# Attention jobs reordered, scores in stacked float32r instead of float32, and two stage offsets changed

**Profiler page.** How to read it: one execution, slowest core, us unless ns; L and a number is a source line. 1 busy time by engine, 2 the same in 40 slices (tenths; PEclk the granted TensorE clock), 3 DMA queues, 4 the chain that set the end, 5 groups by cost and what they waited for, 6 DMA issues and landing times. The chain is left out here.

```text
span 3537.6 us, 49455 instructions
## 1 busy us (share of the span) xinstructions
PE 3309.0 (94%) x17307; PEld 2818.3 (80%) x17307; DVE 2517.5 (71%) x5039; ACT 1197.5 (34%) x2314; POOL 1740.9 (49%) x1038
## 2 busy tenths in 40 slices
PE   4999978889989997999999799999999999999997
PEld 3888856777768887988888678888888888888885
DVE  4111046663259998988888688888888888888888
ACT  3112135551232222766776422222222222222222
POOL 2991000003215433111111277777777878777886
PEclk8999989999989998999999899999999999999998
DMA  5443210013322222666666788888888888888886
GB/s 192 128 132 107 77 49 19 12 54 102 121 89 76 78 71 99 207 249 252 244 234 241 259 267 259 276 268 268 256 273 271 266 258 275 269 265 259 275 261 206
DMA packets 406649, 668.76 MB, mean 189 GB/s; under 512 B 217936, under 2 KB 269208, under 8 KB 403616
## 3 DMA queue, kind: packets, MB, share of 16 engines
q1 hardware_dynamic: 325472, 371.35, 32.6%
q0 software_dynamic: 78656, 286.30, 24.5%
q10 hardware_dynamic: 2304, 8.39, 0.6%
HBM read 567.35 MB, written 97.55 MB: 188 GB/s over the span
## 5 line engine op out<-in xcount | busy, mean ns | idle before, releaser
L2165 PE MATMUL psum<-e_u_hi,e_w_hi 128*128 128x512 f32 x1536 | 600.3, 391 | 21.1 <-POOL e_w_lo L2389 14.3
L2166 PE MATMUL psum<-e_u_lo,e_w_hi 128*128 128x512 f32 x1536 | 599.8, 390 | 0.0
L2167 PE MATMUL psum<-e_u_hi,e_w_lo 128*128 128x512 f32 x1536 | 599.0, 390 | 0.0
L2271 DVE SCALAR_TENSOR_TENSOR acc<-e_row,e_row_weights,acc 128x1024 f32<-128x1024 f32 x256 | 483.9, 1890 | 20.3 <-DMA e_row<-in_expert_up,rows_of 11.2
L2255 DVE TENSOR_TENSOR acc<-acc,psum 128x512 f32<-128x512 f32 x508 | 336.8, 680 | 159.5 <-PE psum L2167 156.0
L2396 POOL TENSOR_TENSOR e_u_lo<-e_up,e_u_hi 128x1024 fp32r<-128x1024 f32 x128 | 383.2, 2994 | 45.0 <-ACT e_u_hi L2195 43.9
L2383 POOL DMA_INDIRECT e_row<-in_expert_up,rows_of x256 | 336.1, 1313 | 64.6 <-issue 52.8
L2165 PEld LDWEIGHTS psum<-e_u_hi,e_w_hi 128*128 128x128 f32 x1536 | 289.6, 189 | 80.7 <-POOL e_w_lo L2389 14.5
L2195 ACT ACTIVATE e_u_hi<-e_up 128x1024 fp32r<-128x1024 f32 x128 | 135.9, 1062 | 634.3 <-DMA e_up<-in_expert_up 415.3
L1865 POOL DMA_INDIRECT g_row<-in_expert_down,rows_of x96 | 110.8, 1154 | 484.8 <-DVE g_row L1836 467.7
L2167 PEld LDWEIGHTS psum<-e_u_hi,e_w_lo 128*128 128x128 f32 x1536 | 289.4, 188 | 60.6
(11 more groups left out here) (281 smaller groups left out, 7825.1 us busy)
## 6 DMA issues: line engine op xcount, KB each, us to landing
e_up<-in_expert_up SPq DMA_DIRECT2D x128, 512.0 KB
e_table<-gate_table SPq DMA_DIRECT2D x128, 384.0 KB
gate_table<-g_table SPq DMA_DIRECT2D x11, 4096.0 KB, 14.9
e_left<-gelus_ahead SPq DMA_DIRECT2D x76, 384.0 KB
e_left<-in_expert_downT SPq DMA_DIRECT2D x51, 512.0 KB
ga_downT<-in_expert_downT SPq DMA_DIRECT2D x49, 512.0 KB
gelus_ahead<-ga_gelu SPq DMA_DIRECT2D x48, 384.0 KB
pw_raw<-in_w_in SPq DMA_DIRECT2D x34, 512.0 KB
```

The costliest lines, as they stand in the source:

```text
L2165: nc.tensor.matmul(to, W_hi[:, q, rows], U_hi[:, q, cols], start=c == mine[0], stop=False)
L2166: nc.tensor.matmul(to, W_hi[:, q, rows], U_lo[:, q, cols], start=False, stop=False)
L2167: mm = nc.tensor.matmul(to, W_lo[:, q, rows], U_hi[:, q, cols], start=False, stop=c == mine[-1])
L2271: nc.vector.scalar_tensor_tensor(out=mine, in0=ring[r][:], scalar=weights[:, k:k + 1], in1=mine, op0=ALU.mult, op1=ALU.add).then_inc(r_use ...
```

**Timings so far.**

| what | us |
|---|---|
| time, median of 3 (3543.44 to 3546.12) | 3544.52 |
| the profiled execution's own time | 3539.33 |
| its span | 3537.6 |
| first score matmul starts | 487.7 |
| last score matmul starts | 771.7 |
| last division starts | 776.1 |
| TensorE busy in the span | 3309.0 (94%) |
| VectorE busy | 2517.5 (71%) |
| ScalarE busy | 1197.5 (34%) |
| GpSimd busy | 1740.9 (49%) |

**Reference program.**

```python
# A: causal window of 128, two key/value heads, relative bias, a sink per head
logits = einsum('bnqhgd,bnkhd->bnhgqk', q, kb) * (HEAD_DIM ** -0.5)   # a block sees itself and the one before
logits = logits + bias[None, None]
logits = where(valid, logits, NEG)
p = softmax(concatenate([logits, sink], -1), -1)[..., :-1]
o = einsum('bnhgqk,bnkhd->bnqhgd', p, vb)
...
# B: full causal attention with forget sums F
s = einsum('bqhd,bkhd->bhqk', qi, k) * (HEAD_DIM ** -0.5)
s = s + Fi[..., :, None] - F[:, :, None, :]
s = where(kpos <= qpos, s, NEG)
p = softmax(s, axis=-1)
return einsum('bhqk,bkhd->bqhd', p, v)
```

**Patch.** The jobs of a pair now alternate between a full and a banded one, and the full rows go long, short, long, short (7, 0, 6, 1, ...). Head by head: 16 jobs of the even head, then 16 of the odd. Queries and keys are split into a float32r high part and the rest. A head's 64-row parts are stacked in 128 rows: the key tile holds the high part in one half and the rest in the other, and the query's high part (and, in a second tile, its rest) stands in both halves, so two float32r matmuls replace one float32 matmul. ScalarE makes the high parts, GpSimd the rests (VectorE for the window keys), and DMAs carry each half to the other partitions. The mask matmul is float32r as well. The exponential runs two jobs ahead instead of three; a job's division comes one job later, ahead of the copy. The bands are read where they lie and not copied. The device loop over the pairs is written out four times.

```diff
@@ -547,6 +547,72 @@
                 mm.then_inc(summed, 1)
 
 
+def half(par):
+    return slice(par * HD, (par + 1) * HD)
+
+
+def fox_high(nc, act, t, p, par):
+
+    c = p + 6
+    if par == 0:
+        if not isinstance(p, int):
+            hold(act, t)
+        nc.scalar.activation(t.qkvT[:, c], t.qkvT[:, c], ACT.Copy, scale=SCALE).then_inc(t.f_scaled, 1)
+        act.wait_ge(t.f_scaled, p + 1)
+    if not isinstance(p, int):
+        hold(act, t)
+    nc.scalar.activation(t.qh[0][par][half(par)], t.qkvT[half(par), c], ACT.Copy).then_inc(t.f_hi, 1)
+    nc.scalar.activation(t.kk[par][half(par)], t.qkvT[half(par), p + 10], ACT.Copy).then_inc(t.f_hi, 1)
+
+
+def fox_low(nc, pool, t, p, par):
+
+    pool.wait_ge(t.f_hi, p * 4 + (2 * par + 1))
+    if not isinstance(p, int):
+        hold(pool, t)
+    nc.gpsimd.tensor_tensor(t.ql[0][par][half(par)], t.qkvT[half(par), p + 6],
+                            t.qh[0][par][half(par)].bitcast(F32), ALU.subtract).then_inc(t.f_lo, 1)
+    pool.wait_ge(t.f_hi, p * 4 + (2 * par + 2))
+    if not isinstance(p, int):
+        hold(pool, t)
+    key = t.qkvT[half(par), p + 10]
+    nc.gpsimd.tensor_tensor(key.bitcast(F32R), key, t.kk[par][half(par)].bitcast(F32), ALU.subtract) \
+        .then_inc(t.f_lo, 1)
+
+
+def fox_pair(sp, t, p, par):
+
+    sp.wait_ge(t.f_hi, p * 4 + (2 * par + 1))
+    sp.dma_start(t.qh[0][par][half(1 - par)].bitcast(F32), t.qh[0][par][half(par)].bitcast(F32)).then_inc(t.f_landed[par], 16)
+    sp.wait_ge(t.f_lo, p * 4 + (2 * par + 1))
+    sp.dma_start(t.ql[0][par][half(1 - par)].bitcast(F32), t.ql[0][par][half(par)].bitcast(F32)).then_inc(t.f_landed[par], 16)
+    sp.wait_ge(t.f_lo, p * 4 + (2 * par + 2))
+    sp.dma_start(t.kk[par][half(1 - par)].bitcast(F32), t.qkvT[half(par), p + 10]).then_inc(t.f_landed[par], 16)
+
+
+def window_high(nc, act, t, i, par):
+
+    if par == 0:
+        nc.scalar.activation(t.qkvT[:, i], t.qkvT[:, i], ACT.Copy, scale=SCALE).then_inc(t.w_scaled, 1)
+        act.wait_ge(t.w_scaled, i + 1)
+    nc.scalar.activation(t.qh[1][par][half(par)], t.qkvT[half(par), i], ACT.Copy).then_inc(t.w_hi, 1)
+
+
+def window_low(nc, pool, t, i, par):
+    pool.wait_ge(t.w_hi, i * 2 + par + 1)
+    nc.gpsimd.tensor_tensor(t.ql[1][par][half(par)], t.qkvT[half(par), i],
+                            t.qh[1][par][half(par)].bitcast(F32), ALU.subtract).then_inc(t.w_lo, 1)
+
+
+def window_pair(sp, t, i, par):
+    sp.wait_ge(t.w_hi, i * 2 + par + 1)
+    sp.dma_start(t.qh[1][par][half(1 - par)].bitcast(F32), t.qh[1][par][half(par)].bitcast(F32)) \
+        .then_inc(t.w_landed[par], 16)
+    sp.wait_ge(t.w_lo, i * 2 + par + 1)
+    sp.dma_start(t.ql[1][par][half(1 - par)].bitcast(F32), t.ql[1][par][half(par)].bitcast(F32)) \
+        .then_inc(t.w_landed[par], 16)
+
+
 def values(nc, m, t, a):
 
 
@@ -561,24 +627,29 @@
     bands = m.sem("v_bands")
     sinks = m.sem("v_sinks")
     negf_out = m.sem("v_negF_out")
-    first_q = [t.q_st[par * HD:(par + 1) * HD, 0, par] for par in range(2)]
+    k_hi = m.sem("v_window_key_high")
+    k_lo = m.sem("v_window_key_low")
+    k_landed = m.sem("v_window_key_landed")
+    consts = m.sem("v_consts")
     vchunks = [5, 14, 15, 16, 17]
     with nc.Block() as block:
         @block.sync
         def _(sp):
-            for g in range(2):
-                for half in range(2):
-                    sp.dma_start(t.kdup[half * HD:(half + 1) * HD, g], t.qkvT[g * HD:(g + 1) * HD, 4]) \
-                        .then_inc(bands, 16)
             sp.dma_start(t.negsink[:], a.sinks.partition_broadcast(P)).then_inc(sinks, 16)
             sp.dma_start(t.band[:], a.band).then_inc(bands, 16)
+            fox_pair(sp, t, 0, 0)
             sp.wait_ge(fv, 4)
             sp.dma_start(t.negf_dram, t.negF[:]).then_inc(negf_out, 16)
             sp.wait_ge(negf_out, 16)
             for par in range(2):
                 sp.dma_start(t.nf[:, par], t.negf_dram[par:par + 1, :].partition_broadcast(P)) \
                     .then_inc(t.negf_in[par], 16)
-            sp.wait_ge(bands, 16 * 5)
+            for g in range(2):
+                sp.wait_ge(k_lo, g + 1)
+                sp.dma_start(t.k_pair[half(1 - g), g].bitcast(F32), t.qkvT[half(g), 4]).then_inc(k_landed, 16)
+            window_pair(sp, t, 0, 0)
+            sp.wait_ge(bands, 16)
+            sp.wait_ge(k_landed, 32)
 
         @block.tensor
         def _(pe):
@@ -595,25 +666,26 @@
         @block.scalar
         def _(act):
 
+            fox_high(nc, act, t, 0, 0)
             act.wait_ge(fv, 1)
             nc.scalar.activation(fe[:], fl[:], ACT.Abs).then_inc(fx, 1)
             act.wait_ge(fx, 1)
             nc.scalar.activation(fe[:], fe[:], ACT.Exp, scale=-1.0).then_inc(fx, 1)
             act.wait_ge(fx, 2)
             nc.scalar.activation(fe[:], fe[:], ACT.Ln, bias=1.0).then_inc(fx, 1)
+            for g in range(2):
+                nc.scalar.activation(t.k_pair[half(g), g], t.qkvT[half(g), 4], ACT.Copy).then_inc(k_hi, 1)
             act.wait_ge(turned, 2 * len(vchunks))
-            for par in range(2):
-                rows = slice(par * HD, (par + 1) * HD)
-                nc.scalar.activation(first_q[par], t.qkvT[rows, 6], ACT.Copy, scale=SCALE).then_inc(t.q_fox, 1)
+            window_high(nc, act, t, 0, 0)
+            nc.scalar.activation(t.ident_r[:], t.ident[:], ACT.Copy).then_inc(consts, 1)
+            nc.scalar.activation(t.mask_r[:], t.mask[:], ACT.Copy).then_inc(consts, 1)
 
         @block.gpsimd
         def _(pool):
             nc.gpsimd.memset(one[:], 1.0).then_inc(fo, 1)
-            pool.wait_ge(turned, 2 * len(vchunks))
-            for par in range(2):
-                nc.gpsimd.memset(t.q_st[(1 - par) * HD:(2 - par) * HD, :, par], 0.0).then_inc(t.q_zero, 1)
-            pool.wait_ge(t.q_zero, 2)
-            nc.gpsimd.tensor_copy(t.k_st[:, 0], t.qkvT[:, 10]).then_inc(t.k_fox, 1)
+            pool.wait_ge(fo, 1)
+            fox_low(nc, pool, t, 0, 0)
+            window_low(nc, pool, t, 0, 0)
 
         @block.vector
         def _(dve):
@@ -638,6 +710,11 @@
                     dve.wait_ge(turned, u + 1)
                     nc.vector.tensor_copy(t.v[:, 4 * q:4 * q + 4, n * P:(n + 1) * P],
                                           m.psum[:, 2 + u % 4].rearrange("p (i c) -> p i c", c=P)).then_inc(copied, 1)
+            for g in range(2):
+                dve.wait_ge(k_hi, g + 1)
+                key = t.qkvT[half(g), 4]
+                nc.vector.tensor_tensor(key.bitcast(F32R), key, t.k_pair[half(g), g].bitcast(F32), ALU.subtract) \
+                    .then_inc(k_lo, 1)
             dve.wait_ge(sinks, 16)
             nc.vector.tensor_scalar(t.negsink[:], t.negsink[:], -1.0, None, ALU.mult).then_inc(copied, 1)
 
@@ -653,17 +730,18 @@
 
 
 
-    JOBS = [(br, par, n if br or not par else TT - 1 - n) for br in (0, 1) for par in (0, 1) for n in range(TT)]
+    ORDER = (7, 0, 6, 1, 5, 2, 4, 3)
+    JOBS = [job for par in (0, 1) for x in range(TT) for job in ((0, par, ORDER[x]), (1, par, x))]
     NJ = len(JOBS)
     NS = sum(1 for j in JOBS if j[0] == 1)
-    FOX = NJ - NS
+    HEAD = 2 * TT
     AHEAD_S = 3
-
-
-    q_st, k_st, nf = t.q_st, t.k_st, t.nf
+    AHEAD_E = 2
+
+
+    nf = t.nf
     scs = [m.at(f"at_scores{x}", [P, S], kb) for x, kb in enumerate((184, 188, 11, 203.75))]
     pT = m.at("at_pT", [P, 2, S], 192)
-    b_st = m.at("at_band", [P, 2, 2 * P], 200)
     mx = m.at("at_max", [P, NJ], 202)
     nm = m.at("at_negmax", [P, NJ], 202.25)
     rs = m.at("at_rowsum", [P, NJ], 202.5)
@@ -671,10 +749,7 @@
     dn = m.at("at_denominator", [P, NJ], 203)
     rc = m.at("at_reciprocal", [P, NJ], 203.25)
     flat = m.psum[:].rearrange("p b n -> p (b n)")
-    q_zero, q_fox, k_fox, negf_in = t.q_zero, t.q_fox, t.k_fox, t.negf_in
-    q_win = m.sem("at_staged_q_window")
-    k_win = m.sem("at_staged_k_window")
-    b_win = m.sem("at_staged_band")
+    negf_in = t.negf_in
     scored = m.sem("at_scored")
     maxed = m.sem("at_maxed")
     negated = m.sem("at_negated")
...
@@ -721,9 +796,11 @@
 
     def pairs(eng, body):
 
-        with eng.Fori(0, PAIRS - 1) as i:
-            body(i, False)
-        body(PAIRS - 1, True)
+        for i in range(PAIRS):
+            body(i, i == PAIRS - 1)
+
+    def window_no(j):
+        return sum(1 for x in JOBS[:j + 1] if x[0] == 1)
 
     def run(i, last, j, *stages):
 
@@ -740,26 +817,26 @@
                 h = i * 2 + par
                 row = t.negf_dram[h:h + 1, :] if isinstance(h, int) else t.negf_dram[bass.ds(h, 1), :]
                 sp.dma_start(nf[:, par], row.partition_broadcast(P)).then_inc(negf_in[par], 16)
-            with sp.Fori(0, PAIRS - 1) as i:
-                for par in range(2):
-
-                    after(sp, maxed, i * NJ + (par + 1) * TT)
-                    load(i + 1, par)
+            for i in range(PAIRS):
+                fox_pair(sp, t, i, 1)
+                window_pair(sp, t, i, 1)
+                if i < PAIRS - 1:
+
```

(117 more changed lines are left out.)

**After the run.** About level: a run takes 0.44% less time than it did.

The changed kernel took 3529.07 us (median of 6, 3526.37 to 3531.16), the kernel before 3544.18 us beside it. The ratio is 0.9956 (95% interval 0.9944 to 0.9968): about 15 us faster, where 47 were forecast.

What follows compares the result with a forecast made beforehand. TensorE was taken to bound attention: 54 us less work gives 195 busy plus 33 idle, 228 of 280 us, 52 less. Contention up to 5 us and a start 0 to 5 us longer leave net 47: 3497 us, between 3474 and 3522.

Steps and rivals of the forecast that it cites:

- TensorE bounds attention, and float32r takes work off its path: Attention: TensorE, busy 247.4 of 280 us, sets the time, so float32r scores and masks shorten the path.
- the saving of 54 us: Scores and masks in attention: about 22 + 18 + 5 + 2 + 7 = 54 us less TensorE work.
- Mixing full and banded jobs "balances" the engines: Job order in attention: a long full job beside each banded one keeps idle time near the 33 us it has.
- Busy time as at full clock, 195 us: TensorE in attention: busy time falls from 247.4 to about 195 us.
- GpSimd's subtractions at up to 5 us: Staging in attention: GpSimd's making of the rests contends with VectorE, costing up to 5 us.
- The two offsets: Job loop of attention: the exponential asked for one job later, counted under balance with no size of its own.
- The start, 0 to 5 us later: Start of attention: a longer start in the stage of the values, costing 0 to 5 us.
- The way to a slower kernel: Eight head changes: late operands stall TensorE about 10 us each, giving about 3560 us; chance of slower 0.04.
- The stage's gain reaches the end of the kernel whole: Behind attention: the stage's 52 us, less staging and start, counts as net 47 us for the kernel.

**Why the prediction was right and wrong.**

Forecast was a kernel 47 us faster, 3497 us in a range of 3474 to 3522. It was 15 us faster, 3529.07 us: the direction was right, the size was not. **The main cause is the new order of the jobs**, a full and a banded one in turn. It was counted as neutral and costs 42 us: with the eight full jobs of a head put first (rows short to long) and its eight banded ones after them ("grouped" below), and all else of the change kept, the kernel took 3486.65 us, 59 less than the kernel before beside it, and attention 222.7 us instead of 264.0.

In attention TensorE's busy time fell by 34.0 us (254.6 to 220.6) where 52 to 54 were forecast, and its idle time rose by 9.7 us (34.1 to 43.7) where none was. The stage began 2.4 us later, and 9.9 us of its lead were lost behind it. That leaves 12.0 us in the profiled executions and 15.1 in the medians.

- **TensorE bounds attention, and float32r takes work off its path: right, the saving of 54 us too large.** Put back to float32 in the changed kernel, scores and mask cost 39.3 us of attention. With the jobs grouped TensorE's busy time is 205.0 us against 254.6 before, 49.6 us less. Two float32r matmuls of 512 columns start 0.23 us apart, as the sum had it.
- **Mixing full and banded jobs "balances" the engines and keeps TensorE's idle time near 33 us: the step that failed.** It is 43.7 us in the alternating order and 18.0 us with the jobs grouped. 40.4 of the 43.7 us are waits for VectorE's copies and divisions; grouped they are 13.8. VectorE works in order: in the timeline it waits 1.67 us for the score of a full job, takes its maximum, and comes to the copy of the earlier full job only then; TensorE has only a banded job's short products to do meanwhile and waits 0.76 us for the copy.
- **Busy time as at full clock, 195 us: missed.** TensorE's clock was granted at 0.94 in the changed attention and at 0.99 with the jobs grouped; the same 1608 matmuls kept it busy for 220.6 and 205.0 us. So the order costs 25.7 us in idle time and 15.6 in busy time. Busy time multiplied by clock is 207 and 203 us, so by this estimate some 11 of the 15.6 are the clock.
- **GpSimd's subtractions at up to 5 us: mis-sized, 12.9 us, and part of what the order costs.** With GpSimd idle after the first pair of heads attention took 251.1 us; leaving out ScalarE's and the DMAs' staging as well gave the same, 251.3. Twelve short additions of VectorE were visibly stretched, three of them from 0.15 to 1.82 us. The Trainium skill, "GPSIMD Engine Reference", section "1. Specifications", names contention with VectorE instructions that have two SBUF inputs. The trace agrees: the stretched addition has two, while the maximum of 896 columns, which reads one input from PSUM, took 1.09 us under the same GpSimd work, as it did before. With the jobs grouped GpSimd makes the same subtractions, and the longest of these additions takes 0.16 us: there they do not meet.
- **What else in the order costs:** that leaves 28.4 of the 41.3 us, 18.4 in idle time and 10.0 in busy time; at the start the alternating order stays at half speed for about 19 us and the grouped one for about 7; from 516 us on both run at full clock, the alternating one as long as GpSimd idles. Two full and two banded jobs in turn, so that maximum and copy of full jobs no longer fall into one step, gave back 10.4 us of attention and 14.1 of idle time; full rows short to long gave nothing (6.9 us slower). The collision seen in the timeline is thus a part. How the rest divides between the remaining waits and the clock isn't settled, and grouped jobs without GpSimd's subtractions weren't run.
- **The two offsets: named, not priced, and they matter.** With the exponential three ahead and the division in its own step, as before, the alternating order took 324.8 us in attention and 3579.95 us in all, slower than the kernel before. Whether they help the grouped order wasn't tried.
- **The loop written out: left out of the sum, 7.1 us.** Written out in the kernel before, with nothing else changed, it took attention from 288.4 to 281.3 us and the kernel to 3537.8 us, 5.9 less. Some of the gain in attention is thus not the float32r scores' at all.
- **The start, 0 to 5 us later: right,** 490.1 against 487.7 us. The way to a slower kernel, TensorE standing for late operands at every change of head, didn't come about: no wait for a DMA is among TensorE's waits in attention. (Its price, eight times 10 us less the 54, comes to about 3570 us and not 3560.)
- **The stage's gain reaches the end of the kernel whole: missed.** The mixing starts 21.9 us earlier and the span ends only 12.0 earlier; 5.6 us go in the routing, 3.7 in the gate table. Routing took 395.8 us before, 400.0 to 401.4 in the changed kernel and all variants of it, and 395.9 when only the loop of the kernel before was written out. Its cause stays open.

**What to carry to other kernels.**

Stages of one job that run at fixed offsets in in-order queues form one machine: a new order of unequal jobs is a change of every queue, not a neutral shuffle, and has to be walked through at its offsets, asking what each engine has to do while the longest item of the other is running. Test the arithmetic and the order apart: here one was worth 39 us and the other cost 41. An order also decides what runs beside what: in one order GpSimd's staging met VectorE's small additions, in the other it did not. Count a wait of TensorE twice, once as idle time and once as the slower clock that can follow it.

**What was not expected of the hardware.**

The clock makes most of the difference in busy time between variants of the same work. TensorE's busy time over attention, always for the same 1608 matmuls: 205.0 us at a granted clock of 0.99, 214.5 at 0.96, 220.6 at 0.94, 224.3 at 0.93, 237.1 at 0.88, 270.5 at 0.77. Busy time multiplied by clock is 203 to 209 us in all six. The clock doesn't follow the total of the gaps: idle time was, in the same order, 18.0, 37.1, 43.7, 29.6, 34.1 and 54.3 us. Nor does one gap decide it. In the changed kernel the clock fell to 0.57 right after an 8 us stretch with 4.84 us of TensorE work; in the kernel before, a stretch with 4.78 us was followed by one at 1.00 (TensorE's busy time stands behind the 8.00, the granted clock third from the end):

```profile
684.00:692.00 8.00, 4.78 (x31) 3.83 (x30) 5.56 (x29) 6.26 (x20) 0.00 (x0) 1.00 0.00 1
692.00:700.00 8.00, 6.30 (x43) 5.39 (x44) 6.42 (x36) 4.50 (x18) 0.00 (x0) 1.00 0.00 0
```

At the start of attention it came back only after 509 us in the changed kernel; in the kernel before it was at 0.90 between 492 and 500 us. The Trainium skill, "TensorE: Matmul & The Clock Gate", section "Part 1: The HAM clock gate", says that the clock is either 1.2 or 2.4 GHz by how busy the array has been. The trace agrees on the levels: the float32r matmuls of 512 columns start 0.43 us apart at 491 us and 0.23 us apart at 590 us.

Writing the device loop of four passes out took 7.1 us off attention.
